# A work area of 17,344 bytes made 17,408, so that the areas behind it move by 64 bytes

### What does this kernel compute?

```
h = rmsnorm(x, norm_g[l])
proj = jnp.einsum('bsd,dn->bsn', h, w_in[l])
...
merged = (gates[:, :, 0] * jnp.einsum('bsc,cd->bsd', ya, w_branch_a[l])
          + gates[:, :, 1] * jnp.einsum('bsc,cd->bsd', yb, w_branch_b[l])
          + gates[:, :, 2] * jnp.einsum('bsc,cd->bsd', yc, w_branch_c[l]))
x = x + jnp.einsum('bsd,de->bse', merged, w_out[l])
...
p = u @ od_w_in[j]
y = gla_branch(p, w_gate_up[j], gla_b_gate[j], gla_norm_g[j]) @ od_w_out[j]
```

### What was edited?

R1 grows from 17,344 to 17,408 bytes (17 x 1024). The areas in front of R1 are of 16,384 bytes each and stay. R2 to R6 and the small areas behind them begin 64 bytes later; before, R2 to R6 began 64 bytes short of a multiple of 1024. The second line of the diff counts the size of the whole from the start of the first area.

```
         for name, size in (("WR", 16384), ("WH", 16384), ("WL", 16384), ("HH", 16384), ("HL", 16384),
-                           ("YH", 16384), ("YL", 16384), ("R1", 17344), ("R2", 16384), ("R3", 16384),
+                           ("YH", 16384), ("YL", 16384), ("R1", 17408), ("R2", 16384), ("R3", 16384),
                            ("R4", 16384), ("R5", 16384), ("R6", 8192), ("ident", 512), ("PRM", 4 * 8 * N_VEC),
                            ("TMP", 4096), ("LAM", 384), ("SMALL", 376)):
             region(name, size)
-        ctx.enter_context(nc.sbuf_tensor("arena", [P, (region.top - nc.sbuf_base + 3) // 4], F32))
+        ctx.enter_context(nc.sbuf_tensor("arena", [P, (region.top - start + 3) // 4], F32))
```

### What does the profiler show before the change?

The page is one execution under the profiler, slowest core; times in us unless marked ns, Lnnn a source line. Parts: engine busy times, 40 slices in busy tenths (PEclk is TensorE's granted clock), DMA queues, the critical chain, the costliest instruction groups (busy, mean ns, idle before and its releaser), DMA issues.

```text
span 1585.8 us, 22200 instructions
## 1 busy us (share of the span) xinstructions
PE 1574.6 (99%) x8985; PEld 1371.4 (86%) x8985; DVE 1161.9 (73%) x1542; ACT 730.6 (46%) x996; POOL 207.6 (13%) x241
## 2 busy tenths in 40 slices
PE   9999999999999999999999999999999999999998
PEld 7888888888998999888898889887878888988887
DVE  5257274567888898656999999985477768677677
ACT  5333242153541356335454554568356436455364
POOL 4992000000000000003232221121100000000000
PEclk9999999999999999999999999999999999999999
DMA  8664643231333332533978998598642223322241
GB/s 248 170 180 124 163 118 103 79 106 54 107 120 94 103 109 88 195 105 130 283 160 211 190 192 217 109 205 181 198 134 78 70 67 107 107 77 72 67 160 67
DMA packets 166634, 211.84 MB, mean 134 GB/s; under 512 B 52176, under 2 KB 102020, under 8 KB 165893
## 3 DMA queue, kind: packets, MB, share of 16 engines
q1 hardware_dynamic: 146725, 176.31, 35.9%
q0 software_dynamic: 18144, 31.99, 11.7%
q10 hardware_dynamic: 1664, 2.13, 0.5%
HBM read 193.63 MB, written 16.78 MB: 133 GB/s over the span
## 4 chain that ended last, share of the span: by engine, by line
PE 96%; DVE 2%; ACT 1%; DMA 1%; issue 0%; DVEq 0%; SPq 0%; ACTq 0%
PE PS L2986 61%; PE PS L3190 20%; PE PS L2964 3%; PE PS L3408 1%; PE PS L3063 1%; PE PS L3340 1%; PE PS L3242 1%; PE PS L3438 1%; PE PS L3173 1%; DMA WL<-in_ev_w_out_dram 1%; PE PS L3156 0%; PE PS L3414 0%; PE PS L3267 0%; PE PS L3268 0%; PE PS L3141 0%; PE PS L3266 0%
## 5 line engine op out<-in xcount | busy, mean ns | idle before, releaser
L1148 ACT ACTIVATE WH<-WR 128x1024 fp32r<-128x1024 f32 x160 | 169.6, 1061 | 417.8 <-PE PS L2986 366.4
L2986 PE MATMUL PS<-HH,WH 128*128 128x512 f32 x800 | 312.1, 390 | 0.8 <-ACT G L1237 0.4
L2986 PE MATMUL PS<-HL,WH 128*128 128x512 f32 x800 | 311.3, 389 | 0.0
L2986 PE MATMUL PS<-HH,WL 128*128 128x512 f32 x800 | 311.3, 389 | 0.0
L1820 DVE TENSOR_TENSOR WL<-WR,WH 128x1024 fp32r<-128x1024 f32 x104 | 139.7, 1351 | 220.3 <-ACT WH L1148 219.8
L1162 ACT ACTIVATE WHS<-WRS 128x1024 fp32r<-128x1024 f32 x112 | 118.1, 1058 | 177.1 <-PE PS L2986 71.4
L2986 PEld LDWEIGHTS PS<-HH,WH 128*128 128x128 f32 x800 | 150.2, 188 | 33.8 <-issue 2.1
L2986 PEld LDWEIGHTS PS<-HH,WL 128*128 128x128 f32 x800 | 150.1, 188 | 31.4
L2986 PEld LDWEIGHTS PS<-HL,WH 128*128 128x128 f32 x800 | 150.2, 188 | 30.7
L1829 DVE TENSOR_TENSOR WLS<-WRS,WHS 128x1024 fp32r<-128x1024 f32 x112 | 136.7, 1222 | 49.6 <-ACT WHS L1162 49.2
L2458 DVE SCALAR_TENSOR_TENSOR TMP<-CP,PRM,TMP 128x512 f32<-128x512 f32 x232 | 155.0, 744 | 0.0
(11 more groups left out here) (540 smaller groups left out, 3424.3 us busy)
## 6 DMA issues: line engine op xcount, KB each, us to landing
WR<-in_w_in_dram SPq DMA_DIRECT2D x56, 512.0 KB, 4.0
WRS<-in_w_in_dram SPq DMA_DIRECT2D x40, 512.0 KB, 3.8
WR<-in_ev_w_in_dram SPq DMA_DIRECT2D x24, 512.0 KB, 5.0
WL<-in_ev_w_in_dram POOLq DMA_DIRECT2D x24, 512.0 KB, 8.0
WRS<-in_od_w_in_dram SPq DMA_DIRECT2D x24, 512.0 KB, 4.1
WR<-in_od_w_in_dram SPq DMA_DIRECT2D x20, 512.0 KB, 4.0
WR<-in_ev_w_in_dram SPq DMA_DIRECT2D x32, 256.0 KB, 3.2
WR<-in_ev_w_out_dram SPq DMA_DIRECT2D x16, 512.0 KB, 5.5
```

The lines of the kernel that those rows point to most:

```text
L1148: act.activation(WH[:, n % RING, :, :], WR[:, n % RING, :, :], ACT.Copy).then_inc(w_hi, 1)
L2986: mm = pe.matmul(out_banks[m], st, mv, start=(kt == 0 and i == 0), stop=(kt == 2 * per - 1 and i == 2))
```

### What were the times without the change?

| what | value |
|---|---|
| time, median of 3 (lowest to highest) | 1587.65 us (1587.35 to 1587.71) |
| the profiled execution: own time, span | 1587.53 us, 1585.8 us |
| busy: TensorE, VectorE, ScalarE | 1574.6, 1161.9, 730.6 us |
| granted clock of TensorE | 0.999 of full speed |
| moved by DMA | 211.84 MB, 134 GB/s on average |
| 256-column matmuls, moving operand in S1, S2, S4 | 312, 312, 240 |
| 256-column matmuls, stationary operand in S1, S2 | 72, 72 |

### What did the forecast say?

TensorE was taken to bound the kernel; 1008 matmuls of 256 columns slowing by 5.5 us (by blocks) to 6.6 us (by means) gave 1587.65 + 6 = 1593.7 us, range 1589.0 to 1596.0.

### Faster or slower?

New time over old: 1.0035, so close to no change.

The kernel after takes 1593.11 us (median of 8, 1592.22 to 1593.98), the one before 1587.68 us in the same measurement (8 runs, 1587.02 to 1588.30): a ratio of 1.0035, with a 95% interval of 1.0025 to 1.0044. It is 5.4 us slower. The profiled execution took 1593.38 us, its span 1591.7 us, at a granted clock of 1.0.

The account below looks back on a forecast made before the run.

Parts of the forecast that it names:

- TensorE bounds the kernel, and nothing can absorb its time: Whole kernel: the chain that ended last runs through TensorE for 96% of the span, so all added time counts.
- Operands on the raster take 283 ns, those 64 bytes short of it 277 ns, and the change moves S1 from the second to the first: Products of 256 columns: HH takes 283 ns, S1 277 ns moving and 276 ns stationary; the change gives up the faster position.
- 1008 such matmuls, at 5.5 us by the starts in one stretch and 6.6 us by mean durations, so 6 us: 864 matmuls with S1, S2 or S4 moving and 144 with S1 or S2 stationary: 5.5 to 6.6 us slower.
- The 512-column products read areas in front and stay: The other products, of 512 columns, read mostly areas in front of R1 and were to keep their time.
- The rival: R3 and R6 are faster places in themselves: S1, S2, S4 keep 277 ns through lying far behind the weights; time stays 1587.7 us; chance of within 0.2%: 0.22.

### Why was the prediction right?

The main cause: 1008 matmuls of 256 columns whose operands S1, S2 and S4 lie in R3 and R6 start 6 ns later after one another once these areas lie on the same raster as the weights, that is, at the multiples of 1024 bytes counted from the start of the first area. (S1, S2 and S4 are sums of parts of the activations; HH and HL, YH and YL hold activations in front of R1, which the change doesn't move, and the weights stream through WH, WL, which don't move either.) They alone lost 5.2 + 0.9 = 6.1 us, summed from the start of each to the start of the next. With R3 and R6, and the small areas behind them, put back 64 bytes short of the raster, and R2, R4 and R5 left on it, the kernel took 1586.3 us, against 1593.1 us with the change and 1587.4 us for the kernel before, measured beside it.

- *TensorE bounds the kernel, and nothing can absorb its time.* Right: its busy time rose by 5.6 us (1574.6 to 1580.2 us), its waits stayed at 5.5 and 5.7 us, and the time rose by 5.4 us. VectorE, ScalarE and the transfers, some of whose areas moved too, made TensorE wait no more than 0.2 us longer. Nor does the step look like collisions with their reads and writes: on S1H with the weights WHS all 104 matmuls start 120 ns apart after the change, where 90 of the 104 had been 113 or 114 ns apart, while ScalarE is busy for 46% of the span; that is an argument and no test.
- *Operands on the raster take 283 ns, those 64 bytes short of it 277 ns, and the change moves S1 from the second to the first.* Right: S1 went to 283 ns as moving and as stationary operand, while HH and G4, not moved, stayed at 283 to 284 ns.
- *1008 such matmuls, at 5.5 us by the starts in one stretch and 6.6 us by mean durations, so 6 us.* Right in size: 6.1 us by starts. The forecast of 1593.7 us lies 0.6 us above the measured 1593.1 us; that it is so close is in part luck, as the next step shows.
- *The 512-column products read areas in front and stay.* This step was not quite right, and small: 288 of them take their stationary operand in turn from OH in YH, which stayed, and OL in R5, which moved. On a common raster they became faster (397, 392 and 390 ns to 389 ns), which gives back 1.2 us by starts. 6.1 less 1.2 is 4.9 us; the other matmuls lost 1.0 us in sum, which makes the 5.9 us between the two profiled executions, and the medians differ by 5.4 us. Neither the 1.2 nor the 1.0 us was in the forecast, and they nearly cancel. The 1.0 us, spread over several kinds, has no shown cause; two layouts without any displacement differed by 0.4 us.
- *The rival: R3 and R6 are faster places in themselves.* It fell. In the kernel after, S1 in R3 takes 283 ns. With a gap of 64 bytes between the weights and all else, HH took 277 ns as stationary and 280 ns as moving operand; with HH to YL 64 bytes short of the weights, HL took 277 ns and S1, in the same R3 on the raster, 282 ns.
- *What kind of distance.* With all areas moved by 64 bytes together nothing changed (1593.0 us, 283 ns on S1): the distance between areas counts, not where one lies. Of the distances tried with S1, S2 and S4 as moving operands, 64 bytes short of the raster gave 6.0 ns a matmul, 64 bytes past it (with the gap behind the weights) 2.2 ns and 128 bytes past it 1.1 ns. Which two reads have to lie apart isn't shown. In the products with OH and OL the longest group before the change was WL moving, OH stationary (397 ns), and with the areas behind R1 128 bytes past the raster WH moving, OH stationary took 396 ns, though WH, WL and OH lay on the raster in both kernels. Only OL, the stationary operand of the matmul beside it, lay off it. So the time can depend on a neighbouring matmul's operand as well, and "the distance between the two operands" is too narrow a rule.

The Trainium skill, on its page "TensorE: Matmul & The Clock Gate", section "Back-to-back issue gap", gives the gap of an isolated matmul at the full clock as columns / 2.4 + 2.5 ns, without a term for where operands lie. For a stream of weight loads and matmuls it gives measured figures, 81 ns at 128 columns and 131 ns at 512. By the formula 256 columns take 109 ns, an estimate, and the change would have moved nothing. The trace doesn't agree: 256 columns take 120 ns on the raster and mostly 113 or 114 ns with the moving operand 64 bytes short of it, and 512 columns with HH to YL moving a mean of 228 ns, all at a granted clock of 0.999 to 1.0.

Open is the mechanism below these numbers: why 64 bytes help 256 columns and hurt 512, why past and short of the raster differ, and why, 64 bytes short of the weights, G4 in either role and HH as stationary operand gained less (mostly 279 to 281 ns) than S1 had (276 and 277 ns). No run here looks into the reads themselves.

### What carries over to other kernels?

Where TensorE has next to no idle time, as here, the offset of operand areas against each other can be a cost of its own: in this kernel 64 bytes between the activations and the weights were worth 2 to 6 ns per matmul of 256 columns and cost 2 to 6 ns per matmul of 512 columns. Tidy multiples were the better place for one width and the worse for the other; before areas are realigned, compare in the trace the means of matmuls of one shape that read different areas, since a layout may hold both cases already, as this one did. Choose the offset by area and by shape: here R3 and R6 off the raster and R5 on it, at 1586.3 us, was the best of the layouts tried, though its lead over the kernel before is within the interval.

### What did the runs show that was not expected?

- The sign turns with the width. With the activations 64 bytes short of the weights, 256-column matmuls on HH and HL went from 120 to 114 ns between starts (6.7 us over 1176), and the 3360 of 512 columns from 228 to 234 ns (20.8 us in all). The steps are close to one size, 5.7 and 6.2 ns. From 256 to 512 columns the distance between starts grows from 120.2 to 227.7 ns on the raster, 0.42 ns a column; 6.2 ns are then about 15 columns, or some 60 bytes of a float32 row, nearly the 64 bytes of the displacement. That is an estimate from these rows and no mechanism.
- A displacement of 64 bytes past the weights cost the same 512-column matmuls only 1.8 ns each (6.1 us), and with S1 moving gave 2.2 ns each where 64 bytes short had given 6.0 ns (1.9 and 5.2 us over 864).
- 128 bytes past the raster, nearly without effect on 256 columns (1.1 ns each with S1, S2 and S4 moving), cost the 288 products with OH and OL as much as 64 bytes short had: 1.2 us by starts, with means of 397, 396 and 389 ns.
- The Trainium skill, on its page "SBUF — State Buffer", section "Operand start alignment", asks for starts at multiples of the element size and says of its rule that it "is about legality, not speed". The traces fit: every layout here keeps that rule, and their times lie between 1586.3 and 1610.6 us.
